# A modulation group moved from TensorE to VectorE, in two halves, in the front of a two-layer transformer block

**Profiler page.** The page is one execution under the profiler, slowest core; times in us unless marked ns, Lnnn a source line. Parts: engine busy times, 40 slices in busy tenths (PEclk is TensorE's granted clock), DMA queues, the critical chain, the costliest instruction groups (busy, mean ns, idle before and its releaser), DMA issues. The chain is left out here.

```text
span 2567.3 us, 25469 instructions
## 1 busy us (share of the span) xinstructions
PE 2343.3 (91%) x7682; PEld 1277.6 (50%) x7682; DVE 1729.9 (67%) x4248; ACT 1154.5 (45%) x3146; POOL 884.3 (34%) x802
## 2 busy tenths in 40 slices
PE   9999999999998999899999998899999888888786
PEld 4787445543553434454545444478755433333222
DVE  4866988876667666757676766564547666666665
ACT  2352568754545444534444444411424444444444
POOL 0000444443444434434444444100114444444442
PEclk9999999999999999999999999999999999999999
DMA  9433999999999999999999999595069999999997
GB/s 370 139 106 113 417 425 426 408 426 427 404 425 427 426 426 414 427 426 426 425 419 424 426 425 427 225 368 205 30 240 391 427 427 427 427 426 427 427 426 320
DMA packets 146682, 949.72 MB, mean 370 GB/s; under 512 B 16496, under 2 KB 22128, under 8 KB 44272
## 3 DMA queue, kind: packets, MB, share of 16 engines
q0 software_dynamic: 112608, 834.72, 77.6%
q1 hardware_dynamic: 33936, 113.37, 11.9%
HBM read 946.98 MB, written 1.05 MB: 369 GB/s over the span
## 5 line engine op out<-in xcount | busy, mean ns | idle before, releaser
L1123 PE MATMUL pY<-uv,diag 128*128 128x512 f32 x3072 | 1450.0, 609 | 183.0 <-ACT diag L1201 181.8
L1356 DVE SCALAR_TENSOR_TENSOR uv<-uv,H 128x1024 f32<-128x1024 f32 x768 | 939.8, 1224 | 559.9 <-DMA uv<-uv_dram,idx 558.5
L1005 POOL DMA_INDIRECT uv<-uv_dram,idx x768 | 862.4, 1123 | 1279.6 <-PE pY L1123 1087.1
L1123 PEld LDWEIGHTS pY<-uv,diag 128*128 128x128 f32 x3072 | 556.3, 191 | 948.7 <-issue 507.3
L1193 ACT ACTIVATE gelu<-dots 128x1 f32<-128x1 f32 x768 | 154.9, 202 | 891.9 <-DVE uv L1356 890.5
L1201 ACT ACTIVATE diag<-cst,coef 128x128 f32<-128x128 f32 x768 | 308.4, 402 | 72.1 <-ACT coef L1197 1.5
L1197 ACT ACTIVATE coef<-gelu,gate 128x1 f32<-128x1 f32 x768 | 226.3, 295 | 28.1 <-ACT gelu L1193 0.4
L1028 PE MATMUL pqs<-hT,wring 128*128 128x256 f32 x512 | 115.6, 379 | 0.7 <-ACT S L1176 0.7
L127 PE MATMUL plh<-hT,wring 128*128 128x256 f32 x512 | 112.5, 380 | 1.6 <-PEq L71 1.6
L1028 PEld LDWEIGHTS pqs<-hT,wring 128*128 128x128 f32 x512 | 97.2, 190 | 26.8 <-issue 15.2
L127 PEld LDWEIGHTS plh<-hT,wring 128*128 128x128 f32 x512 | 96.7, 190 | 15.9 <-issue 2.9
(11 more groups left out here) (450 smaller groups left out, 2145.2 us busy)
## 6 DMA issues: line engine op xcount, KB each, us to landing
wring<-peer_q_dram SPq DMA_DIRECT2D x36, 512.0 KB, 11.4
arena<-ada_w_dram POOLq DMA_DIRECT2D x8, 2048.0 KB, 10.7
wring<-w_in_dram SPq DMA_DIRECT2D x24, 512.0 KB, 3.6
aw<-ada_w_dram POOLq DMA_DIRECT2D x6, 2048.0 KB, 9.9
uv<-uv_dram,idx POOLq DMA_INDIRECT x768, 14.7
arena<-ada_w_dram SPq DMA_DIRECT2D x12, 1024.0 KB, 9.1
arena<-hg_zz_dram SPq DMA_DIRECT2D x16, 512.0 KB, 7.9
wring<-hg_zz_dram SPq DMA_DIRECT2D x16, 512.0 KB, 8.5
```

The lines of the kernel that those rows point to most:

```text
L1005: nc.gpsimd.indirect_dma_start(out=uv[:, n % SLOTS, :], out_offset=None, in_=t[f"uv{l}"], in_offset=bass.IndirectOffsetOnAxis(ap=idx[:, s ...
L1123: last = nc.tensor.matmul(pY[:, b, half * 512:(half + 1) * 512], diag[:, n % DIAGS, :], uv[:, n % SLOTS, D + half * 512:D + (half + 1) * 512],
L1356: v.scalar_tensor_tensor(out=uv[:, j, 0:D], in0=uv[:, j, 0:D], scalar=1.0, in1=H2[:, own, :], op0=ALU.mult, op1=ALU.mult, accum_out=dots[: ...
```

**Timings so far.**

| | before |
|---|---|
| time, median of 3 runs | 2569.86 us (2567.46 to 2570.39) |
| the profiled execution's own time | 2569.05 us |
| its span | 2567.3 us |
| PE (matmul) busy | 2343.3 us, 91% |
| DVE busy | 1729.9 us, 67% |
| ACT busy | 1154.5 us, 45% |
| granted TensorE clock, mean | 0.988 |

**Reference program.**

```python
sc = jax.nn.silu(c)
scc = jax.nn.silu(c_ctx)
for l in range(DEPTH):
    mod = jnp.split((sc @ ada_w[l] + ada_b[l])[:, None, :], N_MOD, axis=-1)
    modc = jnp.split(scc @ ada_w[l] + ada_b[l], N_MOD, axis=-1)
    h = modulate(rms_norm(x, norm1_g[l]), mod[0], mod[1])       # h * (1 + scale) + shift
    hc = modulate(rms_norm(xc, norm1_g[l]), modc[0], modc[1])
    ...
        y, yc = mla_conv_mixer(h, hc, ...)                       # layer 0: h @ w_in, attention, convolution, @ w_out
    ...
    x = x + mod[2] * y
    h2 = modulate(rms_norm(x, norm2_g[l]), mod[3], mod[4])
    x = x + mod[5] * peer_ffn(h2, ...)                           # gathers 16 experts per head and token
```

**Patch.** Group 3 goes from TensorE's list to VectorE's. VectorE makes ctx's eight steps of it behind ctx's norm (a new count, `m_half`, tells of them), TensorE turns that half alone, and VectorE finishes and applies ctx's shift and scale. x's eight steps follow; TensorE turns them between `pair(0)` and `pair(1)`, and x's shift and scale are finished behind VectorE's next group. The turns of group 0 move ahead of TensorE's group 1, and there is one more pair of warming matmuls. The rest is numbering: `modulate` and `turn_part` of VectorE's groups go by the group's own number, and the counts waited for are one higher.

```diff
@@ -146,16 +146,16 @@
         adab = sb("adab", [P, 2, MOD_TILES])
         convw = sb("convw", [P, CONV_T, TAPS])
 
-        def mod_finish(chain, l, parts, columns, who=2):
-
-            n0, n = parts[0] * KT, len(parts) * KT
-            chain(nc.vector.tensor_tensor(modT[:, l].rearrange("p m k c -> p (m k) c")[:, n0:n0 + n, 0:who], columns,
-                                          adab[:, l, n0:n0 + n].unsqueeze(2).broadcast_to([P, n, who]), ALU.add))
+        def mod_finish(chain, l, parts, columns, who=slice(0, 2)):
+
+            n0, n, wide = parts[0] * KT, len(parts) * KT, who.stop - who.start
+            chain(nc.vector.tensor_tensor(modT[:, l].rearrange("p m k c -> p (m k) c")[:, n0:n0 + n, who], columns,
+                                          adab[:, l, n0:n0 + n].unsqueeze(2).broadcast_to([P, n, wide]), ALU.add))
...
@@ -255,7 +255,7 @@
     two = range(2)
     PAIRS = 6
     UNITS = [(m, h) for m in two for h in range(HEADS)]
-    BY_VECTOR, BY_TENSOR = [0, 4, 5, 7, 8, 6], [1, 2, 3, 9]
+    BY_VECTOR, BY_TENSOR = [0, 3, 4, 5, 7, 8, 6], [1, 2, 9]
     Kc, Kx, V, latx, gatedx, convx, ring = arena_mixer(arena)
     wuq = ring[:].rearrange("p j n -> p (j n)").rearrange("p (k n) -> p k n", k=2)
...
@@ -351,11 +352,11 @@
             pool.dma_start(aw[1], t["ada_w"][5]).then_inc(p_loaded[1], 16)
             pool.wait_ge(m_tensor, 2)
             pool.dma_start(aw[2], t["ada_w"][6]).then_inc(p_loaded[2], 16)
-            pool.wait_ge(m_vector, 2)
+            pool.wait_ge(m_vector, 3)
             pool.dma_start(aw[0], t["ada_w"][7]).then_inc(p_loaded[0], 16)
-            pool.wait_ge(m_vector, 3)
+            pool.wait_ge(m_vector, 4)
             pool.dma_start(aw[1], t["ada_w"][8]).then_inc(p_loaded[1], 16)
-            pool.wait_ge(m_vector, 4)
+            pool.wait_ge(m_vector, 5)
             pool.dma_start(aw[0], t["ada_w"][9]).then_inc(p_loaded[0], 16)
 
         def landed(eng, g):
...
@@ -389,15 +390,18 @@
                               start=True, stop=True)
                 last.then_inc(m_rturned, 1)
 
-            def turn_part(i):
-
-                g = BY_VECTOR[i]
-                pe.wait_ge(m_vector, i + 1)
+            def turn_part(g, whose=two):
+
                 for q in range(4):
-                    for x in two:
+                    for x in whose:
                         last = mm(pc[:, 8 * g + 2 * q + x:8 * g + 2 * q + x + 1], part_of(g, x)[:, q * P:(q + 1) * P],
                                   ones[:, 0:1], start=True, stop=True)
-                last.then_inc(m_pturned, 1)
+                return last
+
+            def turned(g):
+
+                pe.wait_ge(m_vector, BY_VECTOR.index(g) + 1)
+                turn_part(g).then_inc(m_pturned, 1)
 
             def sums(who, to):
 
...
@@ -444,16 +448,20 @@
             modulate(0, A[0], whole)
             pe.wait_ge(s_zero, 2)
             sums(1, B[1][:, CX])
+            turned(0)
             modulate(1, A[1], whole)
             pe.wait_ge(s_const, 48)
             turn_rows(0)
-            modulate(2, B[0], whole)
             turn_rows(1)
-            turn_part(0)
-            turn_rows(2)
             keep_warm(nc, po[:], cst, 2)
+            pe.wait_ge(m_half, 1)
+            turn_part(3, [1]).then_inc(m_hturned, 1)
+            keep_warm(nc, po[:], cst, 2)
 
             pair(0)
+            pe.wait_ge(m_fin, 2)
+            pe.wait_ge(m_vector, 2)
+            turn_part(3, [0]).then_inc(m_pturned, 1)
             pair(1)
             pe.wait_ge(n_rs, 1)
             sums(0, B[1][:, XX])
...
@@ -463,7 +471,8 @@
             mm(A[0][:, T:N2], ones[:], lat_sq[:, 2, :], start=True, stop=True).then_inc(l_sum, 1)
             pair(2)
             pair(3)
-            turn_part(1)
+            pe.wait_ge(m_fin, 4)
+            turned(4)
             pair(4)
             pe.wait_ge(s_w, 64)
             pe.wait_ge(l_rs, 5)
...
@@ -620,7 +628,6 @@
             a.activation(rs[:, CX], rs[:, CX], ACT.Sqrt).then_inc(n_root, 1)
             take_rows(1, A[1])
             square(0)
-            take_rows(2, B[0])
             act.wait_ge(m_fin, 2)
             for k in range(0, KT, 2):
                 act.wait_ge(n_y, k + 1)
@@ -637,6 +644,7 @@
             act.wait_ge(l_rs, 2)
             a.activation(lat_rs[:], lat_rs[:], ACT.Sqrt).then_inc(l_root, 1)
             take(0, 3)
+            act.wait_ge(m_fin, 4)
             for k in range(KT):
                 if k == 4:
...
@@ -708,25 +716,28 @@
             fin = Chain(dve, m_fin)
             counts = {"part": 0, "groups": 0}
 
-            def modulate(i, xs):
-
-                g = BY_VECTOR[i]
+            def modulate(g, xs):
+
+                i = BY_VECTOR.index(g)
                 for x in xs:
-                    k, who = divmod(x, 2)
+                    k, who = divmod(x, 2) if g != 3 else (x % KT, 1 - x // KT)
                     if x == 0:
                         landed(dve, g)
                         if g == 8:
                             dve.wait_ge(at["o"], len(UNITS))
                         elif i >= 1:
-                            dve.wait_ge(m_pturned, i if i < 5 else i - 1)
+                            dve.wait_ge(m_pturned, i if g != 6 else i - 1)
                     w, to = aw[slot[g]][:, k * 512:(k + 1) * 512], part_of(g, who)
                     if k == 0:
                         ins = v.tensor_scalar(to, w, scT[:, k, who:who + 1], None, ALU.mult)
                     else:
-                        dve.wait_ge(m_part, 2 * KT * i + x - 1)
+                        dve.wait_ge(m_part, 2 * KT * i + x - (1 if g != 3 else 0))
                         ins = v.scalar_tensor_tensor(out=to, in0=w, scalar=scT[:, k, who:who + 1], in1=to,
                                                      op0=ALU.mult, op1=ALU.add)
                     ins.then_inc(m_part, 1)
+                    if g == 3 and x == KT - 1:
+                        dve.wait_ge(m_part, 2 * KT * i + KT)
+                        dve.sem_inc(m_half, 1)
                     if x == 2 * KT - 1:
                         dve.wait_ge(m_part, 2 * KT * (i + 1))
                         dve.sem_inc(m_vector, 1)
...
@@ -777,15 +788,19 @@
             dve.wait_ge(s_sc, 1)
             modulate(0, range(2 * KT))
             normalize(1)
-            dve.wait_ge(m_pturned, 1)
-            dve.wait_ge(m_rturned, 3)
+            modulate(3, range(KT))
+            dve.wait_ge(m_hturned, 1)
+            dve.wait_ge(m_rturned, 2)
             dve.wait_ge(s_const, 48)
-            mod_finish(fin, 0, (0, 1), pc[:, 0:32].rearrange("p (n c) -> p n c", c=2))
+            early = pc[:, 0:32].rearrange("p (n c) -> p n c", c=2)
+            mod_finish(fin, 0, (0, 1), early[:, :, 1:2], who=slice(1, 2))
             for k in range(1, KT, 2):
                 own = h1[:, k, CX]
                 dve.wait_ge(n_y, k + 1)
                 v.tensor_scalar(own, own, gainT[:, 0, 0, k, 1:2], modT[:, 0, 0, k, 1:2], ALU.mult, ALU.add).then_inc(n_hv, 1)
-            modulate(1, range(2 * KT))
+            modulate(3, range(KT, 2 * KT))
+            modulate(4, range(2 * KT))
+            mod_finish(fin, 0, (0, 1), early[:, :, 0:1], who=slice(0, 1))
             normalize(0)
             dve.wait_ge(l_sum, 1)
             v.tensor_scalar(lat_rs[:, 0, :], A[0][:, 0:T], 1.0 / 256, EPS, ALU.mult, ALU.add).then_inc(l_rs, 1)
...
@@ -797,7 +812,7 @@
                     dve.wait_ge(l_rs, (3, 0, 6)[k])
                 v.scalar_tensor_tensor(out=latc[:, k, :], in0=latc[:, k, :], scalar=vecs[:, V_QG + k:V_QG + k + 1],
                                        in1=lat_rs[:, k // 2, :], op0=ALU.mult, op1=ALU.mult).then_inc(l_rs, 1)
-            modulate(2, range(2 * KT))
+            modulate(5, range(2 * KT))
             taps(60)
             for u in range(len(UNITS) + 2):
                 if u < len(UNITS):
...
@@ -814,14 +829,14 @@
                         dve.wait_ge(at["norm"], w - 1)
                     v.reciprocal(mx[:, 6 + w % 2:7 + w % 2], mx[:, 4 + w % 2:5 + w % 2]).then_inc(at["rd"], 1)
             taps(CONV_T * TAPS)
-            dve.wait_ge(m_pturned, 3)
+            dve.wait_ge(m_pturned, 4)
             mod_finish(fin, 0, (2,), pc[:, 32:48].rearrange("p (n c) -> p n c", c=2))
-            modulate(3, range(2 * KT))
+            modulate(7, range(2 * KT))
             dve.wait_ge(c_sum, 1)
...
```

More of the change, by code:

```diff
@@ L147, in build @@
         convw = sb("convw", [P, CONV_T, TAPS])
-        def mod_finish(chain, l, parts, columns, who=2):
-            n0, n = parts[0] * KT, len(parts) * KT
-            chain(nc.vector.tensor_tensor(modT[:, l].rearrange("p m k c -> p (m k) c")[:, n0:n0 + n, 0:who], columns,
-                                          adab[:, l, n0:n0 + n].unsqueeze(2).broadcast_to([P, n, who]), ALU.add))
+        def mod_finish(chain, l, parts, columns, who=slice(0, 2)):
+            n0, n, wide = parts[0] * KT, len(parts) * KT, who.stop - who.start
```

(44 more changed lines are left out.)

**After the run.** The edit hardly moved the run time (-0.18%).

| | before | after |
|---|---|---|
| time, median of 14 runs | 2569.06 us (2565.09 to 2571.32) | 2563.85 us (2558.40 to 2567.57) |
| profiled execution's own time | 2569.05 us | 2558.40 us |
| its span | 2567.3 us | 2556.6 us |
| PE busy | 2343.3 us | 2336.6 us |
| DVE busy | 1729.9 us | 1741.7 us |

The ratio is 0.9982, with a 95% interval from 0.9975 to 0.9989: about 4.6 us less, from 2.8 to 6.4 us. The medians differ by 5.2 us.

A forecast was written before the change was run, and what follows sets the result against it. TensorE's queue ahead of the first pair was taken as the bound: 8.1 - 3.5 = 4.6 us, less about 1.0 us of turns, 3.6 us; with the clock 4 us, 2569.9 - 4 = 2565.9 us, range 2562.3 to 2569.2 us.

The forecast's parts named there:

- term for the clock: Behind the small matmuls, at half clock from 46 to 50 us: 1 us more won if the clock stays up, or it falls anyway.
- TensorE alone sets the pace: From 27 us to the first pair at 48.29 us TensorE works without a break; VectorE is idle for 13.16 us.
- sum of work: TensorE's queue through the first two pairs: 8.1 us off, 3.5 us on, then about 1.0 us of turns; 3.6 us left.
- VectorE in time: VectorE's half group takes 6.0 us, done near 39 us; the other half ends near 50 us, as the first pair does.
- no new wait: VectorE's other half ends near 50 us and its next group near 62 us, when x's sums are ready; no wait added.
- small jobs split by warming: Ahead of the first pair: with warming between the small jobs the clock may stay up, winning 1 us, or fall anyway.
- all behind follows TensorE: Projections, attention and the gathers of the first expert layer follow TensorE and should keep the shift.
- way to a slower kernel: VectorE late, holding up the second pair and x's norm, and the clock falling twice: 2571 us; chance of slower 0.07.

**Why the forecast of 4 us less held, though its term for the clock was too small.**

**The main cause: TensorE's queue lost a 7 us job.** The forecast said that TensorE alone sets the pace ahead of the first projection, and VectorE has the time. Shown: with the product of group 3 put back on TensorE, its result unread and all else as changed, the stretch from the end of ctx's sums to the start of x's sums (behind the first two pairs) went from 30.54 to 36.70 us, at full clock (1.00) in both, and the kernel from 0.9982 to 1.0005 of the time before. TensorE had no idle time in that stretch before; VectorE had 13.16 us of it. The stretch took 35.80 us before the change, so it became 5.26 us shorter: about 3.6 us of that is work that left TensorE's queue, net of what was added to it, and about 1.7 us is the clock.

**The sum of work was right to 0.1 us.** The forecast took 8.1 us off (product and one set of turned rows) and added 4.5 us (turns of each half 1.0 each, a second pair of warming matmuls 1.7, a wait for ScalarE's copy 0.8), 3.6 us net. By the starts in the traces: 6.96 + 0.90 off, 0.81 + 1.80 + 0.79 + 0.82 on, 3.64 us. Single terms were off by up to 0.2 us and cancelled. The wait is 0.72 us idle in the trace.

**VectorE in time: right, with little to spare.** The half group took 6.0 us as forecast (eight operations from 30.41 to 36.40 us, 0.75 us each). x's half was done 0.8 us before TensorE could turn it. VectorE then waited 1.88 us for those turns, and started x's norm at 59.33 us, 3.97 us behind the start of x's sums instead of 3.65 us; the 0.3 us were made up in its next wait, 4.45 us where it was 4.78 us before the change. The forecast said that there is no new wait; there is one, and it costs nothing.

**Halving was needed.** With the whole group made before ctx's shift and scale, VectorE took 12.1 us for it, the kernel was at 1.0005 (0.9996 to 1.0014) of the time before, and the gain was gone. In its trace the stretch was 7.19 us longer than with the halves: 3.72 us because TensorE waited for VectorE, and 3.47 us because jobs behind that wait ran at half clock (0.51 from 43 to 50 us).

**The term that was mis-sized: the clock.** The forecast counted 1 us if the clock stayed up, and put 0.4 us into its sum because it might fall anyway. It stayed up in both profiles of the changed kernel (1.00 from 20 to 60 us), and that was worth 1.7 us. Before, the granted clock fell to half (0.50 from 47 to 50 us) behind a run of small matmuls (42.17 to 45.77 us): the warming took 2.52 us against 1.80 us after the change, and the first two pairs 14.78 us against 13.81 us for the next two pairs at full clock, 1.69 us together (0.72 + 0.97). The work of 3.64 us, less 0.08 us by which the first two pairs take longer with turns between them (13.89 against 13.81 us), and these 1.69 us make 5.25 of the 5.26 us. Both profiles of before show the half clock, and neither of the changed kernel, so 5.3 us is what the traces give, beside 4.6 us (2.8 to 6.4) by the timed ratio. The forecast of 4 us lies inside that interval: the timed runs alone could not tell 4 from 5.3 us. Of the 2.05 us between the forecast time, 2565.9 us, and the measured 2563.85 us, 0.8 us is the time before itself, 2569.86 us in 3 runs and 2569.06 us in 14.

**What is not settled: which part of the change keeps the clock up.** The forecast left open whether the clock stays up or falls anyway with the small jobs split by warming, and both came: 1.00 from 20 to 60 us in both profiles of the changed kernel, 0.57 from 36 to 40 us and 0.51 from 43 to 50 us with the whole group in front, where warming also stands between the small jobs. That the split is what holds the clock up was the author's guess, and no run shows it. Moving the turns of group 0 alone did not keep it up (0.50 from 45 to 48 us). The kernel with the product put back kept full clock (1.00 from 42 to 50 us), with warming on both sides of the four turns; the changed kernel without its second pair of warming matmuls kept it too (1.00 from 36 to 50 us), in spite of 0.72 and 1.19 us of idle time. But with the whole group in front the clock fell near 36.3 us (0.55 from 36 to 38 us), behind the same jobs, begun from the end of ctx's sums on within 0.02 us of the same times, that it outlived in the changed kernel. So the order of work in this stretch doesn't decide alone; what came earlier in the execution, from 12 to 14 us, differed between the two, and no run here separates it from chance. Two profiles of each kernel can't say how often the changed one meets the fall. In the traces of before TensorE has no idle time from the end of ctx's sums to the fall: it was busy through the 3.6 us of matmuls with one or two columns and on into the warming matmuls, where the clock fell (0.50 from 47 to 50 us, and 0.57 from 44 to 48 us in the second profile). The second fall with the whole group in front, at 43.0 us (0.52 from 43 to 44 us), stands behind a gap of 1.98 us.

**The shift reaches the end.** The forecast said that all behind follows TensorE. From x's sums to the first gather it is 188.98 to 189.00 us in seven of the eight profiled executions of all kernels and 188.18 us in the other. Putting the product back lengthened the stretch by 6.16 us and the timed kernel by 5.9 us, so no loss in the gathers shows. That time's interval, about 3 us either way, leaves room for a loss of a part.

The way to a slower kernel that the forecast named as the strongest, VectorE late and the clock falling twice with a time of 2571 us, came in a milder form with the whole group in front: the clock was at half there in two stretches (0.57 and 0.51), and the median was 2568.8 us.

**What to carry to other kernels.**

Where one engine works without a gap ahead of a join (a point that needs the results of several engines) and another stands idle, moving the job can pay even if the idle engine needs longer for it, but cut it so that only the part that the join wants comes first: here 6 us of VectorE's work replaced 7 us of TensorE's, and with 12 us in one piece the gain was gone, in part by the clock. Add up starts, not busy times, of the jobs in the queue; the wait that a removed job used to hide (0.72 us for a copy) comes back. And give the clock its own term: here half clock just behind the place of the change cost 1.7 us, which were gone in both profiles of the changed kernel, and with the whole group in front the half clock lay at 36 to 40 us (0.57) and at 43 to 50 us (0.51).

**What the runs showed of the hardware that I had not expected.**

- The granted clock fell to half with TensorE busy: behind 3.6 us of matmuls with 1 or 2 columns, in the warming that followed, in both profiles of the kernel before (0.50 from 47 to 50 us, and 0.57 from 44 to 48 us). It cost 1.7 us each time.
- The fall isn't fixed by the order of work in this stretch: after equal jobs from the end of ctx's sums to 36.3 us it came in one kernel (0.55 from 36 to 38 us, whole group in front) and not in another (1.00, the changed kernel).
- In the changed kernel's first profile, a chain in which each operation of VectorE needs the one before it ran at 0.78 us per 128x512 operation (5.48 us for 7, from 30.92 us, reading `arena`); with two chains taken in turn it was 0.67 us (9.36 us for 14, from 49.41 us, reading `aw`). No run separates the order from the buffer read.
